# Prompt softmax token by token with its row maximum, and four output gate groups set between the last units

## The chip, the cores and the metric

One Trainium2 chip, 8 NeuronCores. Every core runs the same program on one of the 8 prompt sequences (2048 tokens) and on 16 of the 128 sample sequences (4 tokens each); nothing passes between the cores. The metric is the device time of one launch in microseconds, that of the slowest core, as the median of several runs.

## The reference, cut to what matters

One layer of a hybrid decoder. A combined projection gives retention q/k/v/gate, the input of a convolution branch, the memory queries and three gate logits per channel. The change touches branch C, cross-attention of the prompt into 256 memory tokens, and the gate of that branch:

```python
s = einsum('blhd,bnhd->bhln', q, mem_k) * (256 ** -0.5)
p = softmax(s, axis=-1)                      # over the 256 memory tokens, 4 heads of 256
o = einsum('bhln,bnhd->blhd', p, mem_v)
gates = sigmoid(gate_logits).reshape(B, L, 3, 1024)
merged = gates[:, :, 0] * ret_out + gates[:, :, 1] * conv_out + gates[:, :, 2] * xa_out
x = x + merged @ w_out
```

After it comes the feed-forward part, `x + relu(RMSNorm(x) @ w_up)^2 @ w_down`, and a final RMSNorm. The samples (decode) run the same layer with states and memory caches of their own.

## The kernel before, in words

**Tiles and stages.** The 2048 prompt tokens are done as two tiles (`u` = 0, 1) of NT = 1024 tokens, each 8 chunks (`c`) of 128 tokens and two halves (`hf`) of 512. A tile passes through GLU and convolution, then for each pair of heads `j` q, k, v, g with retention and the first gate s0, then the stages of this change: **qx** (memory queries, two weight blocks j of 4 column groups m and 2 halves), the scores, and **s2** (the third gate's logits, token-major, `token_group`) together with **ox** (probabilities times values). Then s1 with co (second gate and convolution output), the output projection, and the feed-forward part, which is over half of the tile's time.

**Who does what.** The order of each engine's work is written out by hand, one program per engine, tied together by counting semaphores (`Count`: `hit` raises, `at` is awaited). TensorE fills PSUM banks, which `bank` hands out in a ring: 8 banks, but 6 in tile 0's stages here, since two hold sample sums. An allocation waits until what was last in that bank has been evicted by the engine named at its allocation. VectorE copies the query groups out (L1897, `qxT`), ScalarE takes Exp of the scores (L1397, `eT`), Sigmoid of the s2 groups (L1406, a ring of four rows `ta`). VectorE takes the reciprocal of the denominator (L1910; `vaug` carries a column of ones, so the 257th column of an ox product is the sum of the exponentials) and multiplies ox by it and by the gate (L1917, a ring of four rows `td`). GpSimd adds the result to `merged` (L2213) and issues the weight loads (`loads`), which wait for the last matmul on the block that had the slot.

**The scores before.** They are computed transposed, memory tokens on partitions: for each head, memory half n and token half one bank of 128x512, two matmuls (L956). Exp has no maximum and writes `eT`, which is then the stationary operand of ox (L991). Scores of heads 0 and 1 stand between the groups of the second qx block, those of heads 2 and 3 in a burst behind it; then for each c one s2 group and two ox products.

**Samples.** In tile 0 pieces of the sample work stand between the groups, at places listed in `STATE_IT` (`samples_at(it)`, called by every engine's program): a state piece reads a retention state cast to bf16 by ScalarE (L1143, one place earlier), gives it to TensorE (L556, L568) and VectorE updates it (L1554). SyncE's queue stores the state back and loads the next (L2283, L2275). In the qx stage the pieces stand at slots 1, 4, 8, 11, 14 of 16 (-15 to -2), then at c = 1, 4, 7 and on.

The queues that issue DMAs here are SyncE's and GpSimd's.

Of the kernel before, what the change touches and what calls it, by code (L numbers as in the profile page):

```python
# [8 lines left out]
BF16 = dt.bfloat16  # L9
AF = mybir.ActivationFunctionType  # L10
ALU = mybir.AluOpType
# [6 lines left out]
NT = 1024  # L18
# [104 lines left out]
def program(known):  # L123
# [107 lines left out]
    pT_s = tile("pT_s", [2, 128], BF16, at=td_at + 5632)  # L231
    ta = [tile("ta%d" % i, [512]) for i in range(4)]
# [47 lines left out]
    eT = [tile("eT%d" % h, [2, NT], BF16, at=r_at + 16384 + 4096 * h) for h in range(4)]  # L280
# [182 lines left out]
    def tensor_program(pe):  # L463
# [249 lines left out]
        for u in range(NTILES):  # L713
# [234 lines left out]
            def scores(h, i):  # L948
                n, hf = i // 2, i % 2
                key = P + ("sx", h, n, hf)  # L950
                b, s, v = bank(key, a_out, *key)
                if v:
                    pe.wait_ge(s, v)
                pe.wait_ge(d_out.s, d_out.at(*P, "qx", h // 2, 2 * (h % 2) + 1, hf))
                for e in range(2):
                    ins = pe.matmul(PS[b], kTm[:, 2 * h + e, C(n)], qxT[h // 2][:, 2 * (h % 2) + e, H(hf)], start=e == 0,  # L956
                                    stop=e == 1)
                ins.then_inc(mm.s, mm.hit(*key))

            for j in range(2):  # L960
                blk = P + ("qx", j)
                w = wblock(blk)
                for m in range(4):
                    for hf in range(2):
# [6 lines left out]
                        if j == 1:  # L971
                            scores(m // 2, 2 * (m % 2) + hf)
                        if u == 0:
                            samples_at(8 * j + 2 * m + hf - N_QX)
                if u == 0:
                    s_columns(blk, ("s", "qx", j), (a_out, "s", "qx", j), actS)
            for h in (2, 3):
                for i in range(4):
                    scores(h, i)
            for j in range(2):  # L980
                for c in range(NC):
                    token_group("s2", j, c, (a_out, *P, "s2", j, c))
                    for hh in range(2):
# [5 lines left out]
                        pe.wait_ge(a_out.s, a_out.at(*P, "sx", h, 1, c // 4))  # L989
                        for n in range(2):  # L990
                            ins = pe.matmul(PS[b][:, 0:HD + 1], eT[h][:, n, C(c)], vaug[:, n, h, :], start=n == 0, stop=n == 1)  # L991
# [105 lines left out]
    def scalar_program(act):  # L1097
# [80 lines left out]
        for u in range(NTILES):  # L1178
# [208 lines left out]
            if u == 0:  # L1387
                for n in range(N_QX // 2):
                    samples_at(n - N_QX)
            for h, i in [(h, i) for h in range(NH) for i in range(4)]:  # L1390
                if u == 0 and i == 0 and h % 2 == 0:
                    s_queries(h // 2)
                if u == 0 and h < 2:
                    samples_at(4 * h + i - N_QX // 2)
                key = P + ("sx", h, i // 2, i % 2)
                act.wait_ge(mm.s, mm.at(*key))
                act.activation(eT[h][:, i // 2, H(i % 2)], PS[BANK[key]], AF.Exp, scale=1.0 / 16.0).then_inc(  # L1397
                    a_out.s, a_out.hit(*key))
            for j in range(2):
                for c in range(NC):  # L1400
# [4 lines left out]
                    act.wait_ge(mm.s, mm.at(*key))  # L1405
                    act.activation(t, PS[BANK[key]], AF.Sigmoid).then_inc(a_out.s, a_out.hit(*key))  # L1406
# [73 lines left out]
    def vector_program(dve):  # L1480
# [121 lines left out]
        for u in range(NTILES):  # L1602
# [288 lines left out]

            for j in range(2):
                for m in range(4):
                    for hf in range(2):
                        key = P + ("qx", j, m, hf)
                        dve.wait_ge(mm.s, mm.at(*key))
                        dve.tensor_copy(qxT[j][:, m, H(hf)], PS[BANK[key]]).then_inc(d_out.s, d_out.hit(*key))  # L1897
                        if u == 0:
                            samples_at(8 * j + 2 * m + hf - N_QX)
# [147 lines left out]
    def gpsimd_program(pool):  # L2047
# [27 lines left out]
        def k_load(sq):  # L2075
            if sq < 2:
                pool.wait_ge(mm.s, mm.at("p", 0, "sx", 3, 1, 1))
# [5 lines left out]
        def v_load(sq):  # L2083
            if sq < 2:
                pool.wait_ge(mm.s, mm.at("p", 0, "sx", 3, 1, 1))
# [174 lines left out]
    def sync_program(sp):  # L2260
# [46 lines left out]
        for u in range(NTILES):  # L2307
# [85 lines left out]
            if u:  # L2393
                sp.wait_ge(mm.s, mm.at(*P, "sx", 3, 1, 1))
# [183 lines left out]
```

## Time and profile before

| | |
|---|---|
| time, median of 3 runs | 1605.55 us (1605.03 to 1607.12) |
| profiled execution: its time | 1604.35 us |
| profiled execution: span of the slowest core | 1602.8 us (cores 1592.1 to 1602.8) |
| TensorE busy | 1465.2 us, 91% |
| VectorE, ScalarE, GpSimd busy | 50%, 37%, 35% |
| the stages of the change, slowest core | 366 to 446 us (tile 0), 1172 to 1243 us (tile 1) |

Busy time is the time in which an engine executes instructions; starts are us from the start of the span. A merged line of matmuls ends some 0.17 us later than the next one starts, since they are pipelined: their pace is read from start to start. The chain that ended last is followed back from the last instruction.

### The profile page before, as it was taken

The numbers are of one execution on the slowest core, as the hardware profiler recorded it, in microseconds if no ns is written. First come the engines' busy times: TensorE is split into PE (matmuls) and PEld (weight loads), VectorE is DVE, ScalarE is ACT, GpSimd is POOL, SyncE is SP. The second block draws the span as 40 slices with busy tenths as digits, with TensorE's granted clock in tenths as the row PEclk, the third lists the DMA queues.
The fourth block names the chain that finished last, engine by engine and source line by source line (L and its number), as shares of the span: only waits on it lengthen the run. The fifth ranks groups of instructions, "written<-read, shape, count | busy, mean of one in ns | idle before, by whom it ended". The sixth has DMA issues, their size and how long they took to land.

```text
span 1602.8 us, 28838 instructions; the slowest of 8 cores (1592.1 to 1602.8 us)
## 1 busy us (share of the span) xinstructions
PE 1465.2 (91%) x9526; PEld 756.2 (47%) x9526; DVE 809.4 (50%) x1474; ACT 586.6 (37%) x982; POOL 559.7 (35%) x590
## 2 busy tenths in 40 slices
PE   2899979989998688999979998889999998999998
PEld 1456435544543443445434565454445454444443
DVE  3455676464642443444445355776554235444345
ACT  2222275662421353342443221675734124302102
POOL 2665446460443110111114574467435431000001
PEclk9899999999999898999979999999999999999999
DMA  9577762646888789999967673346355156535422
GB/s 234 97 161 122 116 119 35 130 77 145 169 212 172 174 173 172 180 169 179 165 171 173 151 149 66 69 87 119 54 118 87 29 96 143 84 58 80 64 43 112
DMA packets 168630, 198.59 MB, mean 124 GB/s; under 512 B 7662, under 2 KB 152302, under 8 KB 168314
## 3 DMA queue, kind: packets, MB, share of 16 engines
q0 software_dynamic: 92544, 106.31, 44.2%
q1 hardware_dynamic: 75946, 90.45, 18.7%
q8 instruction: 84, 1.38, 0.3%
q14 instruction: 56, 0.46, 0.1%
HBM read 265.68 MB, written 39.31 MB: 190 GB/s over the span
## 4 chain that ended last, share of the span: by engine, by line
PE 76%; DMA 7%; DVE 6%; issue 5%; ACT 3%; POOL 2%; SPq 0%; DVEq 0%; ACTq 0%; POOLq 0%
PE ps L470 63%; PE ps L750 4%; DMA xin<-xp 3%; DMA wbuf<-w_in 2%; DMA S32s<-sret 2%; DVE td L1740 1%; PE ps L568 1%; PE ps L580 1%; PE ps L956 1%; PE ps L991 1%; POOL ta L2180 1%; PE ps L888 1%; DVE yv L1725 1%; ACT v_bf L1291 1%; DVE xs L1484 1%
## 5 line engine op out<-in xcount | busy, mean ns | idle before, releaser
L470 PE MATMUL ps<-actT,wbuf 128*128 128x512 bf16 x2304 | 527.2, 387 | 14.2 <-DMA wbuf<-w_in 4.7
L470 PE MATMUL ps<-wbuf,actT 128*128 128x512 bf16 x1536 | 355.9, 382 | 12.4 <-ACT ta L1352 3.4
L470 PEld LDWEIGHTS ps<-actT,wbuf 128*128 128x128 bf16 x2304 | 224.9, 99 | 289.8 <-issue 41.6
L470 PE MATMUL ps<-wbuf,rT 128*128 128x512 bf16 x1024 | 232.6, 384 | 3.7 <-ACT e_s L1155 3.6
L470 PEld LDWEIGHTS ps<-wbuf,actT 128*128 128x128 bf16 x1536 | 148.2, 98 | 180.0 <-issue 21.9
L1987 DVE SCALAR_TENSOR_TENSOR rT<-ps,ta 128x512 bf16<-128x512 f32 x128 | 88.6, 692 | 164.4 <-ACT ta L1450 164.4
L470 PEld LDWEIGHTS ps<-wbuf,rT 128*128 128x128 bf16 x1024 | 98.3, 99 | 122.6 <-issue 13.2
L1450 ACT ACTIVATE ta<-ps 128x512 f32<-128x512 f32 x128 | 76.4, 597 | 207.5 <-PE ps L470 207.5
L2114 POOL TENSOR_TENSOR Ab<-wtab,chant 128x1152 bf16<-128x1152 bf16 x64 | 133.8, 2121 | 47.3 <-PE ps L750 35.7
L2007 DVE TENSOR_TENSOR merged<-ps,merged 128x512 f32<-128x512 f32 x128 | 88.1, 690 | 113.9 <-PE ps L470 112.9
L1740 DVE TENSOR_TENSOR td<-ps,cs 128x512 f32<-128x512 f32 x128 | 79.7, 684 | 15.8 <-PE ps L470 10.3
L2058 POOL DMA_DIRECT2D wbuf<-w_dn x16 | 14.1, 883 | 188.9 <-PE ps L470 161.2
L2058 POOL DMA_DIRECT2D wbuf<-w_in x40 | 36.6, 917 | 110.9 <-PE ps L556 48.8
L750 PE MATMUL ps<-up,Ab 128*128 128x256 bf16 x576 | 71.5, 286 | 0.6 <-DVE gns L1666 0.6
L2064 POOL TENSOR_SCALAR sml<-sml 128x1 f32<-128x1 f32 x50 | 13.1, 261 | 165.9 <-ACT xs L1103 127.3
L481 PE MATMUL ps<-ident_b,xs 128*128 128x128 bf16 x272 | 26.3, 255 | 48.5 <-DVE xs L1484 48.4
L1936 DVE TENSOR_TENSOR td<-ps,ta 128x512 f32<-128x512 f32 x32 | 22.1, 692 | 87.8 <-PE ps L470 63.2
L2221 POOL TENSOR_TENSOR mbf<-merged,td 128x512 bf16<-128x512 f32 x32 | 40.6, 1270 | 66.1 <-DVE td L1936 66.0
L750 PEld LDWEIGHTS ps<-up,Ab 128*128 128x128 bf16 x576 | 58.0, 102 | 12.0 <-issue 0.9
L470 PE MATMUL ps<-wbuf,zT 128*128 128x512 bf16 x256 | 61.3, 383 | 0.0
L2180 POOL TENSOR_TENSOR ta<-ta,rowg 128x512 f32<-128x512 f32 x32 | 40.6, 1270 | 56.2 <-ACT ta L1338 30.7
L1617 DVE TENSOR_TENSOR uc<-ps,ta 128x512 bf16<-128x512 f32 x32 | 34.4, 1075 | 50.8 <-ACT ta L1189 50.8
(236 smaller groups left out, 1887.9 us busy)
## 6 DMA issues: line engine op xcount, KB each, us to landing
wbuf<-w_in POOLq DMA_DIRECT2D x40, 1024.0 KB, 13.9
S32s<-sret SPq DMA_DIRECT2D x32, 512.0 KB, 7.3
srs<-S32s SPq DMA_DIRECT2D x32, 512.0 KB, 7.5
wbuf<-w_up POOLq DMA_DIRECT2D x16, 1024.0 KB, 12.4
wbuf<-w_dn POOLq DMA_DIRECT2D x16, 1024.0 KB, 9.8
xin<-xp SPq DMA_DIRECT2D x24, 512.0 KB, 7.5
Kb<-ck POOLq DMA_DIRECT2D x16, 512.0 KB, 10.1
Vb<-cv POOLq DMA_DIRECT2D x16, 512.0 KB, 11.8
```

The source lines that it names most:

```text
L470: ins = pe.matmul(out, lhsT(kc), rhs(kc), start=kc == 0, stop=kc == 7)
L481: ins = pe.transpose(PSB[b][:, C(dc)], x[:, C(dc)], ident_b)
L750: ins = pe.matmul(PS[b][:, gi * NP:(gi + 1) * NP], a[:, 2 * gp + gi, m, :], us_[:, 2 * gp + gi, m:m + NP], start=m == 0, stop=m == MT - 1)
L1450: act.activation(t, PS[BANK[key]], AF.Square).then_inc(a_out.s, a_out.hit(*key))
L1617: dve.tensor_tensor(uc[cc % 2][:, :, hf * 128:(hf + 1) * 128], PS[BANK[key]].rearrange("p (n r) -> p r n", r=PH), t.rearrange("p (n r) -> ...
L1740: dve.tensor_tensor(r, p, t, ALU.mult).then_inc(d_out.s, d_out.hit(*k, i))
L1987: dve.scalar_tensor_tensor(rT[j // 2 % 2][:, j % 2 * 4 + m, H(hf)], PS[BANK[key]], 0.0, tar(key), ALU.is_gt, ALU.mult).then_inc(d_out.s, d ...
L2007: dve.tensor_tensor(x, PS[BANK[key]], x, ALU.add).then_inc(d_out.s, d_out.hit(*key))
L2058: pool.dma_start(out=wbuf[s], in_=wsrc(b), max_dma_last_dim=2048).then_inc(wcast[s].s, wcast[s].hit(b))
L2114: ins = pool.tensor_tensor(Ab[cc % 2][:, gi].rearrange("p m (c k) -> p (m c) k", k=32), wtab[:, g, :].unsqueeze(2).broadcast_to([128, MT * ...
L2180: pool.tensor_tensor(tar(key), tar(key), rowbt[:, H(j)], ALU.mult).then_inc(p_out.s, p_out.hit(*key))
L2221: pool.tensor_tensor(mbf[:, c, H(j)], merged[:, c, H(j)], tdr(key), ALU.add).then_inc(p_out.s, p_out.hit(*key))
```

## The change

- Scores are computed token-major in 16 units `k` (j = k // 8, c = k % 8): four matmuls give 128 tokens x (2 heads x 256 memory tokens) in one bank.
- VectorE (`peak`) takes the maximum over the 256 for both heads and multiplies it by -1/16; ScalarE (`probs`) takes Exp with that as its bias, one activation per head, into a bf16 view of a `td` row; TensorE transposes the row (`probs_T`, four 128x128); ScalarE copies the result into `eT` (`probs_turned`).
- In 16 slots (one qx group each, now halves outermost) unit k's scores stand in slot k+4, its transposes in slot k+6. Units 12 to 15 follow behind slot 15, each with one s2 group (j = 0, c = 0..3) behind its scores.
- Those four s2 groups are copied by VectorE into `ta`; ScalarE takes their Sigmoid later, in place, at the head of the ox loop. For c < 4 of j = 0 the ox loop has no s2 group; units 14 and 15 are transposed at its first two steps.
- ScalarE's `samples_at` now comes after `probs` in a slot.
- Waits for the last old score become waits for unit 15.

```diff
+            def probs_T(k):
+                key = P + ("pT", k)
+                b, s, v = bank(key, a_out, *key)
+                if v:
+                    pe.wait_ge(s, v)
+                pe.wait_ge(a_out.s, a_out.at(*P, "px", k))
+                for i in range(4):
+                    ins = pe.transpose(PSB[b][:, C(i)], td_b[row_of.get(("td", P + ("px", k)), 0)][:, C(i)], ident_b)
+                ins.then_inc(mm.s, mm.hit(*key))
...
+                        if slot >= 6:
+                            probs_T(slot - 6)
+                        if slot >= 4:
+                            scores(slot - 4)
...
-            for h in (2, 3):
-                for i in range(4):
-                    scores(h, i)
+            for k in range(12, 16):
+                probs_T(k - 2)
+                scores(k)
+                token_group("s2", 0, k - 12, (d_out, *P, "s2", 0, k - 12))
             for j in range(2):
                 for c in range(NC):
-                    token_group("s2", j, c, (a_out, *P, "s2", j, c))
+                    if j or c >= 4:
+                        token_group("s2", j, c, (a_out, *P, "s2", j, c))
+                    if j == 0 and c < 2:
+                        probs_T(14 + c)
...
+            for slot in range(16):
+                if slot >= 6:
+                    probs_turned(slot - 6)
+                if slot >= 4:
+                    probs(slot - 4)
+                if u == 0:
+                    samples_at(slot - N_QX)
+                    if slot % 8 == 7:
+                        s_queries(slot // 8)
...
+                    if j == 0 and c < 4:
+                        act.wait_ge(d_out.s, d_out.at(*key))
+                        act.activation(t, t, AF.Sigmoid).then_inc(a_out.s, a_out.hit(*key))
...
+            def peak(k):
+                t, s, v = row("td", P + ("px", k), mm, *P, "pT", k)
+                dve.wait_ge(s, v)
+                dve.wait_ge(mm.s, mm.at(*P, "sx", k))
+                mx = sml[:, 44 + 2 * (k % 2):46 + 2 * (k % 2)]
+                dve.tensor_reduce(mx, PS[BANK[P + ("sx", k)]].rearrange("p (h n) -> p h n", h=2), mybir.AxisListType.X,
+                                  ALU.max).then_inc(d_norm.s, d_norm.hit(*P, "mx", k))
...
+                dve.tensor_scalar(sml[:, 48 + 2 * (k % 2):50 + 2 * (k % 2)], mx, -1.0 / 16.0, None, ALU.mult).then_inc(
+                    d_norm.s, d_norm.hit(*P, "nm", k))
...
+            for k in range(12, 16):
+                peak(k)
+                key = P + ("s2", 0, k - 12)
+                dve.wait_ge(mm.s, mm.at(*key))
+                dve.tensor_copy(tar(key), PS[BANK[key]]).then_inc(d_out.s, d_out.hit(*key))
```

## Rows read from the trace of the kernel before

**Rows 1.** The page: busy time of TensorE; the chain that ended last, by engine.
```profile
PE 1465.2 (91%) x9526; PEld 756.2 (47%) x9526; DVE 809.4 (50%) x1474; ACT 586.6 (37%) x982; POOL 559.7 (35%) x590
PE 76%; DMA 7%; DVE 6%; issue 5%; ACT 3%; POOL 2%; SPq 0%; DVEq 0%; ACTq 0%; POOLq 0%
```

**Rows 2.** Windows of both stages: stretch, length, busy by engine, clock, DMA share.
```profile
366.00:446.00 80.00, 79.55 (x537) 41.80 (x535) 46.22 (x110) 29.60 (x45) 21.73 (x18) 1.00 0.78 171
1172.00:1243.00 71.00, 71.00 (x411) 35.77 (x409) 34.79 (x91) 24.78 (x41) 27.85 (x26) 1.00 0.61 116
```

**Rows 3.** Timeline, tile 0, ScalarE and TensorE: start, duration, instruction, idle before it.
```profile
386.93 1.05 ACT L1143 ACTIVATE Sbfs<-S32s 128x1024 bf16<-128x1024 f32 x1
...
388.33 1.89 PE L470 MATMUL ps<-actT,wbuf 128*128 128x512 bf16 x8
390.06 0.59 PE L956 MATMUL ps<-qxT,kTm 128*128 128x512 bf16 x2
390.49 0.34 PE L556 MATMUL ps<-qTs,Sbfs 128*128 128x4 bf16 x8
...
410.11 0.34 PE L556 MATMUL ps<-qTs,Sbfs 128*128 128x4 bf16 x8 [0.45 <-ACT Sbfs L1143]
```

**Rows 4.** Timeline, tile 0 after the stages: SyncE's queue, ScalarE, TensorE.
```profile
492.92 0.57 SPq L2275 DMA_DIRECT2D S32s<-sret  x1
...
505.77 1.06 ACT L1143 ACTIVATE Sbfs<-S32s 128x1024 bf16<-128x1024 f32 x1 [8.75 <-DMA S32s<-sret]
...
506.97 0.35 PE L556 MATMUL ps<-qTs,Sbfs 128*128 128x4 bf16 x8 [5.46 <-ACT Sbfs L1143]
...
548.30 1.01 PE L481 MATMUL ps<-ident_b,xs 128*128 128x128 bf16 x8 [11.24 <-DVE xs L1484]
```

**Rows 5.** Timeline, TensorE in the retention stage: 128-column transposes, 256-column matmuls.
```profile
312.12 0.40 PE L851 MATMUL ps<-ident_b,kT 128*128 128x128 bf16 x4
312.35 0.39 PE L859 MATMUL ps<-qT,kT 128*128 128x128 bf16 x4
...
319.96 0.60 PE L888 MATMUL ps<-v_bf,kt 128*128 128x256 bf16 x4
320.39 3.62 PE L470 MATMUL ps<-wbuf,actT 128*128 128x512 bf16 x16
```

**Rows 6.** Timeline, VectorE: query copy, 256-column maximum and its factor, gated ox.
```profile
390.33 0.69 DVE L1897 CAST qxT<-ps 128x512 bf16<-128x512 f32 x1 [1.47 <-PE ps L470]
...
591.68 0.41 DVE L1560 TENSOR_REDUCE sml<-ps 128x1 f32<-128x256 f32 x1
592.20 0.15 DVE L1563 TENSOR_SCALAR sml<-sml 128x1 f32<-128x1 f32 x1
...
1210.68 0.88 DVE L1917 SCALAR_TENSOR_TENSOR td<-ps,sml,ta 128x256 f32<-128x256 f32 x2 [1.43 <-ACT ta L1406]
```

**Rows 7.** Timeline, ScalarE: two scaled activations; table loads; sigmoid.
```profile
207.09 0.82 ACT L1291 ACTIVATE v_bf<-ps,cvt 128x256 bf16<-128x256 f32 x2
...
576.33 1.28 ACT L1155 ACT_TABLE_LOAD   x1
...
1208.62 1.28 ACT L1406 ACT_TABLE_LOAD   x1 [0.65 <-PE ps L470]
1209.91 0.60 ACT L1406 ACTIVATE ta<-ps 128x512 f32<-128x512 f32 x1
```

**Rows 8.** TensorE after idle time: timeline, and the window of 161 us.
```profile
161.18 1.43 PE L470 MATMUL ps<-actT,wbuf 128*128 128x512 bf16 x4 [2.48 <-ACT ps L1246]
161.00:165.00 4.00, 3.82 (x11) 0.58 1.07 206
832.13 3.57 PE L470 MATMUL ps<-wbuf,rT 128*128 128x512 bf16 x8 [3.57 <-ACT e_s L1155]
```

**Rows 9.** DMA issues, 366 to 446 us: KB each, median us to landing.
```profile
wbuf<-w_co POOLq DMA_DIRECT2D x1, 1024.0 KB, 22.2
```

More of the change, by code:

```diff
@@ L231, in program @@
     pT_s = tile("pT_s", [2, 128], BF16, at=td_at + 5632)
+    td_b = [t.bitcast(BF16)[:, 0:512] for t in td]
     ta = [tile("ta%d" % i, [512]) for i in range(4)]
@@ L279, in program @@
     qxT = [tile("qxT%d" % j, [4, NT], BF16, at=r_at + 8192 * j) for j in range(2)]
-    eT = [tile("eT%d" % h, [2, NT], BF16, at=r_at + 16384 + 4096 * h) for h in range(4)]
+    eT = tile("eT", [NH, 2, NT], BF16, at=r_at + 16384)
     rT1 = tile("rT1", [8, NT], BF16, at=r_at + 16384)
@@ L962, in tensor_program @@
                 w = wblock(blk)
-                for m in range(4):
-                    for hf in range(2):
+                for hf in range(2):
+                    for m in range(4):
+                        slot = 8 * j + 4 * hf + m
                         key = P + ("qx", j, m, hf)
@@ L1385, in s_queries, with probs, probs_turned @@
                     a_out.s, a_out.hit(*key))
[L1387 to L1395, printed above, removed]
+            def probs(k):
+                key = P + ("px", k)
+                p = td_b[row_of.get(("td", key), 0)]
+                act.wait_ge(d_norm.s, d_norm.at(*P, "nm", k))
+                for hh in range(2):
+                    q = 48 + 2 * (k % 2) + hh
+                    ins = act.activation(p[:, hh * NMEM:(hh + 1) * NMEM], PS[BANK[P + ("sx", k)]][:, hh * NMEM:(hh + 1) * NMEM],
+                                         AF.Exp, scale=1.0 / 16.0, bias=sml[:, q:q + 1])
+                ins.then_inc(a_out.s, a_out.hit(*key))
+            def probs_turned(k):
+                j, c = divmod(k, NC)
+                key = P + ("pT", k)
                 act.wait_ge(mm.s, mm.at(*key))
-                act.activation(eT[h][:, i // 2, H(i % 2)], PS[BANK[key]], AF.Exp, scale=1.0 / 16.0).then_inc(
+                act.activation(eT[:, 2 * j:2 * j + 2, :, C(c)],
+                               PSB[BANK[key]][:, 0:512].rearrange("p (h n t) -> p h n t", h=2, n=2), AF.Copy).then_inc(
                     a_out.s, a_out.hit(*key))
+            for slot in range(16):
[4 more added lines that the diff above has]
+                if u == 0:
+                    samples_at(slot - N_QX)
+                    if slot % 8 == 7:
+                        s_queries(slot // 8)
+            for k in range(12, 16):
+                probs_turned(k - 2)
+                probs(k)
+            probs_turned(14)
+            probs_turned(15)
             for j in range(2):
```

48 lines of the change are left out of this document (28 added, 20 removed).

## The prediction

> **What bounds the kernel now.** I read the page first: TensorE is busy 91% of the span and carries 76% of the chain that ended last, the next engine (VectorE) is at 50% [rows 1]. What adds TensorE work, or makes it wait, is paid in full unless a stage already waits for something else. So I then read the two stages that the diff touches, one in each token tile, by windows: in 366 to 446 us (tile 0) and 1172 to 1243 us (tile 1) TensorE is busy 150.55 of 151 us at a granted clock of 1.00 [rows 2]. Nothing hides extra TensorE work here. The only wait in either stage is 0.45 us for a state cast [rows 3]. Last I read what follows in tile 0, since a later stall could take up a delay: TensorE waits 5.46 us at 507 us and 11.24 us at 548 us [rows 4].
>
> **TensorE work.** The scores keep their moving columns: 32 matmuls of 512 per tile become 64 of 256. Four matmuls of 256 take from 319.96 to 320.39, 0.43 us, and two of 512 take 390.06 to 390.49, 0.43 us [rows 3, 5]: no change. New are 16 groups of four 128-column transposes per tile. Such a group takes 312.12 to 312.35, some 0.22 us, with no gap to the next matmul [rows 5]. 32 groups x 0.22 = **+7.0 us**. (The Trainium skill, TensorE: Matmul & The Clock Gate, section Back-to-back issue gap, has about 81 ns per matmul of 128 columns with its weight load. The trace shows 0.22/4 = 55 ns. By the page the 128 transposes would cost 10.4 us, the sum 3.3 us more.)
>
> **The chain per unit in the steady slots.** Between scores(k) and probs_T(k), TensorE issues two weight groups of 1.73 (388.33 to 390.06), one scores and one transpose group: 3.46 + 0.43 + 0.22 = 4.1 us. The chain is: 0.27 until VectorE starts (TensorE moves on at 390.06, the CAST starts at 390.33), the maximum over 512 columns 0.69 (between the 0.41 of the 256-column reduce and the 0.69 of every 512-column VectorE operation; I take the upper), 0.11 + 0.15 for the -1/16 multiply, 0.15 to ScalarE, 0.82 for two 256-column activations with a pointer operand, 0.15 back: 2.34 us [rows 3, 6, 7]. Even with the Exp table load of 1.28 at k=0 it fits into 4.1. VectorE has room: 0.61 + 0.95 of 2.4 us. After slot 15 the pieces between are one s2 group, one transpose and one scores group, 1.73 + 0.43 + 0.22 = 2.38 for probs_T(11), then more: I take 0.1 us of stall a tile, and 0.5 if the reduce or exp is slower.
>
> **State pieces in tile 0.** Until now ScalarE casts the state for slots 11 and 14 ahead of that slot's exp (386.93, used at 390.49) [rows 3]. Now the cast stands behind probs of the slot before: it ends 2.19 + 1.05 us after scores, TensorE can go on 0.15 later (3.39), but gets there after 1.73 + 0.22 + 0.43 = 2.38. That is 1.0 us in slots 11 and 14; at slot 8 the sample columns that TensorE does first cover it. **+1.9 us**. Queued behind the cast is only the next probs_turned, which has a slot to spare.
>
> **The end of the units, tile 1.** The four copies put s2 groups between the last units, but then ox of c=0..3 runs without any group between, and nobody has taken a sigmoid yet. Time 0 is the end of scores(15) on TensorE: s2 group to 1.73, probs_T(14) 1.95, ox pair 2.39, probs_T(15) 2.61, pairs c=1, c=2 to 3.49, half of c=3 to 3.71. The ring has 8 PSUM banks; the tenth allocation from probs_T(14) is the bank of ox(0,0). ScalarE meanwhile: probs_turned(15) starts 2.88, ends 3.48 (0.60), table load to 4.76, sigmoid of c=0 to 5.36; VectorE starts 0.17 later and frees the bank after one half of a 0.88 pair, 6.0; TensorE goes on at 6.15 [rows 6, 7]. Stall 2.4, and 0.2 more for the second bank: with the 0.1 above, 2.7 us. In the kernel before the same table load sat at 1208.62 beside a weight group with all eight banks free and cost nothing; its cover is gone. From both sides: 2.1 if the handovers between the engines (0.27, 0.17, 0.15) cost nothing, 3.1 if the sigmoid from SBUF takes the 1.05 of a 1024-column activation [rows 3].
>
> **The end, tile 0.** Here samples_at(1) stands after pair c=1 and the cast for it after the first sigmoid: 5.26 + 1.05 + 0.15 = 6.46 us against TensorE at 3.05: stall 3.4. With six banks the following pairs wait some tenths for VectorE, say 0.3; the 0.45 us wait of before goes. **+3.25 us**.
>
> **The clock after such a stall.** After 2.48 us idle at 161.18 four matmuls take 1.43, half speed, and 161 to 165 us was granted 0.58; after 3.57 idle at 832.13 eight take 3.57 instead of 1.73 [rows 8]. The level is 1.2 instead of 2.4 GHz for some us. I add 1.7 in tile 1 (idle 2.4, close to the first row: 0.42 of 4 us) and 2.3 in tile 0 (1.84 in the first eight of the second row, and an estimated half more of a group): **+4.0 us**, bounds 0 (the clock stays) and 6 (two groups at half speed in each).
>
> **What costs nothing.** The K and V loads and the xts load wait for scores(15) in place of the last old score: GpSimd's own order puts the first K load into the co stage, and xts is read in the out stage, both behind the whole s2 loop. The weight loads for s1 and co now wait for a later ox pair; from there to s1 there are 12 groups x 1.73, 12 pairs x 0.44 and state pieces, over 26 us, against 22.2 us to landing [rows 9]; without that cover they would cost the difference.
>
> **Sum.** 7.0 + 1.9 + 2.7 + 3.25 + 4.0 = 18.9 us on the profiled 1602.8 span; with the 1.55 between span and its time of 1604.35, 1623.2. The median of the runs is 1.2 above the profiled one, and the later waits may give back about a microsecond. **Forecast 1623 us.**
> (The Trainium skill, ScalarE: Activation LUTs, section What ACT_TABLE_LOAD costs, counts 1.28 us plus 1.38 us of drain for each switch. In the trace a load begins at 576.33 with no idle time ahead of it, and at 1208.62 it takes 1.28 and the sigmoid follows at 1209.91 [rows 7]: no drain. By the page both end stalls grow by 1.38 and the sum by 2.8.)
>
> **Rivals.** (1) The later waits of tile 0 swallow its delay. The wait at 507 us, with a half clock behind it like that of 832 us, is 5.46 + 1.8 = 7.3 us. For it: it ends with a DMA. Against: that load is issued at 492.92 in step with TensorE's progress (behind the state store of that moment) and has landed 12.8 us later (the cast at 505.77), so it moves along [rows 4]. It gives 1623 - 7 = 1616. (2) More than I count: ScalarE or VectorE late in most slots, or the clock falls in slots 11 and 14 too, 1.8 each, and state loads collide with weight loads that now issue closer to them: +4 to +10, 1630. (The Trainium skill, the same TensorE page, section A second HAM failure mode, says that short idling between groups through cycling banks makes the clock swing. In this trace the 0.45 us before 410.11 left the stage at a full grant.) (3) The other side: faster. Tile 0's stage is 11 to 12 us longer and its DMA queues, busy 0.78 of 366 to 446 [rows 2], get ahead; if the waits of 5.46 and 11.24 us and 1.8 us of half clock behind each go altogether (20.3), it ends at 1603. It decides only if both go, past 18.9 us; since both are issued by progress I hold it unlikely. (4) The change does nothing measurable: the same with only most of it returned.
>
> **How the numbers follow.** The worked case 0.58, its own range 1618 to 1628 (clock term 0 to 6, stalls 0.6 less to 0.4 more in each tile). Rival 1 0.20, rival 2 0.12, rival 4 0.05, rival 3 0.05. 0.2% of the time, 3.2 us, is about what can be told from no change. Range for 8 in 10: from rival 1 with part of the clock term gone, 1611, to rival 2's middle, 1631. Faster 0.05, same 0.05, slower 0.90.
>
> **What would show it.** After: 128 transposes of 55 ns in two groups of 64; in tile 1 one TensorE wait of about 2.4 us for VectorE's td just behind the third ox pair, with half-speed matmuls behind it; in tile 0 about 1 us for Sbfs before slots 11 and 14, 3.4 us before the state piece of c=1; one table load each directly behind the last transposed copy; the waits for xs and Sbfs after 446 us unchanged in length. I am wrong if those later waits shrink, if the steady slots stall, or if the clock stays full.

## The result, and the profile after

The changed kernel takes 1631.51 us (median of 4 runs, 1630.34 to 1635.08), the kernel before, run beside it, 1605.55. The ratio is 1.0162, 95% interval 1.0142 to 1.0181: slower by 26.0 us. In some executions the cores of one die run some per cent longer at a lower granted clock; medians and ratios here leave such executions out, and of a profile with such a die only the other die's cores are read. Forecast were 1623 and 1611 to 1631, so the direction was right, the size was about 70% of what came, and the time lies half a microsecond outside the range.

The page of after: first the span of the slowest core (core 2; core 1 was the slowest before), then busy time, share and instructions of each engine.

```profile
span 1630.8 us, 29431 instructions; the slowest of 8 cores (1613.5 to 1630.8 us)
PE 1465.5 (90%) x9561; PEld 768.9 (47%) x9718; DVE 840.1 (52%) x1546; ACT 612.3 (38%) x1046; POOL 560.3 (34%) x590
```

Against [rows 1], VectorE has 31 us more work and ScalarE 26, TensorE's busy time has not moved although 192 matmuls were added (PEld, the weight loads, has all of them: 9718 against 9526; 157 matmul records are missing in this trace), and the span is longer. A busy time with missing records cannot carry the comparison, so from here on I go by the moments at which TensorE starts a stretch.

The eight cores don't reach the change at the same moment: the first sample matmul of tile 0's attention stage begins between 355 and 365 us, and the slowest core (2) is the one that began last. What spreads them I did not trace. So I took the stretches on every core and averaged. In such a table a "stage" runs from one TensorE landmark to the next; the "q stage" runs from the last block of convolution matmuls (`up,Ab`) to the first transposes of the retention. In us, before absolute, the others as the difference to it:

```
                        first  tile 0     to the    tile 1   tile 1     tile 1     end of all
                        360us  attention  next q    q stage  retention  attention  (mean of 8)
before (lengths)        360.5  84.7       529.1     56.7     134.0      75.9       -
after                   +0.3   +11.5      +0.5      +5.3     -1.1       +8.2       +24.0
```

"To the next q" is everything between the end of tile 0's attention stage (446 us) and that block (979 us); the stretches after tile 1's attention sum to -0.7. So there are three places: the two attention stages that the diff edits (+19.7) and, not on my list, the q stage of tile 1 (+5.3), whose code the diff doesn't touch.

The two attention stages first. The waits of TensorE in tile 0 on core 2 (timeline: start, duration, instruction, in brackets the idle time before it and who ended it), with the matmuls behind the last one:

```profile
398.02 0.34 PE L557 MATMUL ps<-qTs,Sbfs 128*128 128x4 bf16 x8 [0.78 <-ACT Sbfs L1162]
...
406.95 0.34 PE L557 MATMUL ps<-qTs,Sbfs 128*128 128x4 bf16 x8 [0.78 <-ACT Sbfs L1162]
...
425.42 0.35 PE L557 MATMUL ps<-qTs,Sbfs 128*128 128x4 bf16 x8 [3.19 <-ACT Sbfs L1162]
...
428.36 3.30 PE L471 MATMUL ps<-wbuf,actT 128*128 128x512 bf16 x8
431.50 0.60 PE L1010 MATMUL ps<-vaug,eT 128*128 128x257 bf16 x4
431.94 0.34 PE L557 MATMUL ps<-qTs,Sbfs 128*128 128x4 bf16 x8
```

These are the forecast waits: two state casts in slots 11 and 14 (0.78 each, counted 1.0), then the cast behind the first sigmoid (3.19, counted 3.4), and behind it matmuls at about half speed: the group of eight takes 3.14 from start to start, against 1.73 in [rows 3]. From 425.42 to the next state piece at 431.94 it is 6.52 us. By the starts of the same pieces in the kernel before (0.27 and 0.54 for the sample matmuls, 0.44 for a pair, 1.73 for a group) it would be 3.86. So the half clock costs 2.7 here (granted 0.52 from 425.4 to 431.4 us), and 2.7 to 3.1 on each of the eight cores, 2.8 on the mean. Tile 1, same core:

```profile
1201.85 0.60 PE L958 MATMUL ps<-kTm,qxT 128*128 128x256 bf16 x4 [0.92 <-DVE qxT L1954]
...
1238.98 1.37 PE L1010 MATMUL ps<-vaug,eT 128*128 128x257 bf16 x10
1242.68 0.38 PE L1010 MATMUL ps<-vaug,eT 128*128 128x257 bf16 x2 [2.33 <-DVE td L1982]
1242.96 3.00 PE L471 MATMUL ps<-wbuf,actT 128*128 128x512 bf16 x7
```

The 2.33 is the forecast stall (2.4) at the ring's bank, in the middle of pair c=3. What ends it stands on ScalarE and VectorE (first ScalarE, then VectorE):

```profile
1238.57 1.26 ACT L1420 ACTIVATE eT<-ps 128x512 bf16<-128x512 bf16 x2
1239.85 1.28 ACT L1446 ACT_TABLE_LOAD   x1
1241.14 2.19 ACT L1446 ACTIVATE ta<-ta 128x512 f32<-128x512 f32 x4
```

```profile
1241.94 0.88 DVE L1982 SCALAR_TENSOR_TENSOR td<-ps,sml,ta 128x256 f32<-128x256 f32 x2 [2.76 <-ACT ta L1446]
```

The last transposed copy ends, the table load starts at once, the first of the sigmoids now taken from SBUF ends, VectorE starts, and the bank comes free. The chain per unit is short enough too: the maximum over two heads takes 0.69 and its factor 0.17 on VectorE, the two activations 0.84 on ScalarE, and TensorE shows no wait for the transposes' input in either tile.

```profile
1211.88 0.69 DVE L1940 TENSOR_REDUCE sml<-ps 128x2 f32<-128x512 f32 x1
1212.74 0.17 DVE L1945 TENSOR_SCALAR sml<-sml 128x2 f32<-128x2 f32 x1 [0.17 <-DVE sml L1940]
```

```profile
1213.30 0.84 ACT L1412 ACTIVATE td<-ps,sml 128x256 bf16<-128x256 f32 x2 [1.27 <-DVE sml L1945]
```

Now the third place. Core 2 of after, the wait in the q stage and the window behind it (stretch, length, TensorE busy, granted clock, DMA share, GB/s); then the VectorE operation it waits for:

```profile
1006.05 16.45 PE L471 MATMUL ps<-actT,wbuf 128*128 128x512 bf16 x62 [5.24 <-DVE yvs L1762]
```

```profile
1005.00:1011.00 6.00, 4.95 (x12) 0.50 0.38 63
```

```profile
1004.84 0.68 DVE L1762 TENSOR_TENSOR yvs<-ps,cvp 128x512 f32<-128x512 f32 x1
```

Before (core 1), the same two, and the first of the matmuls (`accS`) that follow the q groups:

```profile
990.73 10.52 PE L470 MATMUL ps<-actT,wbuf 128*128 128x512 bf16 x48 [1.41 <-DVE yvs L1719]
1001.09 1.03 PE L908 MATMUL ps<-accS,onesb 128*128 128x256 f32 x4
```

```profile
989.90 0.68 DVE L1719 TENSOR_TENSOR yvs<-ps,cvp 128x512 f32<-128x512 f32 x1
```

The wait was 1.41 and is 5.24, and half clock follows. The program text at this place is the same. What differs is the number of PSUM banks handed out before it. `bank()` hands them out around a ring; the change takes 16 more per tile (one for each unit's transposed probabilities). In this stage of tile 1 the ring has seven banks, and bank 6 is one of them although it still holds the samples' convolution sums until VectorE's last copy `yvs`. 16 mod 7 is 2, so the group that gets bank 6 is now two groups earlier: two groups less of work before the wait, 2 x 1.73 = 3.5 of the 3.8 us by which it is longer (it ends with `yvs`, wherever TensorE stands). The rest is the half clock behind it. From the end of the wait to `accS` it is 10.36 us for 48 matmuls on all eight cores of before, 0.216 each; in after it is 64 matmuls (62 of them in core 2's trace), which would take 13.8 and take 15.4 to 16.8, 2.0 more on the mean. Together that is +5.5. The last convolution block, which stands ahead of all this and behind a wait of 4.0 us for GpSimd, differs by itself: 6.4 to 6.7 us in before, 5.1 to 6.8 in after.

### The profile page after: what moved, and what is told of

Its sections match the earlier page's. It is cut to its first block, busy times and chain, and to the rows that moved or that the text cites. A ratio compares the mean times of both kernels' runs of the same rounds, so it can differ in the third digit from the quotient of the medians.

```text
span 1630.8 us, 29431 instructions; the slowest of 8 cores (1613.5 to 1630.8 us)
## 1 busy us (share of the span) xinstructions
PE 1465.5 (90%) x9561; PEld 768.9 (47%) x9718; DVE 840.1 (52%) x1546; ACT 612.3 (38%) x1046; POOL 560.3 (34%) x590
## 3 DMA queue, kind: packets, MB, share of 16 engines
q8 instruction: 86, 1.41, 0.4%
## 4 chain that ended last, share of the span: by engine, by line
PE 71%; DMA 10%; issue 6%; DVE 6%; ACT 4%; POOL 2%; SPq 1%; DVEq 0%; ACTq 0%; POOLq 0%
PE ps L471 59%; PE ps L751 4%; DMA S32s<-sret 3%; DMA xin<-xp 3%; DMA wbuf<-w_in 2%; DMA zc<-scr_z 1%; PE ps L569 1%; DVE td L1783 1%; PE ps L581 1%; PE ps L958 1%; POOL ta L2245 1%; PE ps L889 1%; ACT zT L1296 1%; PE ps L1010 1%; DVE xs L1527 1%
## 5 line engine op out<-in xcount | busy, mean ns | idle before, releaser
L471 PE MATMUL ps<-actT,wbuf 128*128 128x512 bf16 x2236 | 518.1, 387 | 25.0 <-DMA wbuf<-w_in 5.9
L471 PE MATMUL ps<-wbuf,actT 128*128 128x512 bf16 x1482 | 351.7, 385 | 14.2 <-ACT ta L1371 3.5
L471 PE MATMUL ps<-wbuf,rT 128*128 128x512 bf16 x994 | 228.6, 384 | 5.6 <-ACT e_s L1174 3.4
L2052 DVE SCALAR_TENSOR_TENSOR rT<-ps,ta 128x512 bf16<-128x512 f32 x128 | 88.5, 692 | 162.3 <-ACT ta L1493 162.3
L2001 DVE TENSOR_TENSOR td<-ps,ta 128x512 f32<-128x512 f32 x32 | 22.1, 692 | 87.2 <-PE ps L471 62.4
L751 PEld LDWEIGHTS ps<-up,Ab 128*128 128x128 bf16 x576 | 57.6, 101 | 11.5 <-issue 0.9
```

What stands on the lines that cost most here:

```text
L471: ins = pe.matmul(out, lhsT(kc), rhs(kc), start=kc == 0, stop=kc == 7)
L751: ins = pe.matmul(PS[b][:, gi * NP:(gi + 1) * NP], a[:, 2 * gp + gi, m, :], us_[:, 2 * gp + gi, m:m + NP], start=m == 0, stop=m == MT - 1)
L2052: dve.scalar_tensor_tensor(rT[j // 2 % 2][:, j % 2 * 4 + m, H(hf)], PS[BANK[key]], 0.0, tar(key), ALU.is_gt, ALU.mult).then_inc(d_out.s, d ...
```

## The experiments

Each ratio is against runs of the kernel before on the same chip, with its 95% interval. The table of stretches for the runs made to settle the three places (us, mean of 8 cores, difference to before):

```
                        first  tile 0     tile 1   tile 1     tile 1     end of all
                        360us  attention  q stage  retention  attention  (mean)
after                   +0.3   +11.5      +5.3     -1.1       +8.2       +24.0
a0  (after again)       +0.1   +11.7      +4.9     -0.7       +8.0       +24.7
e1  (phase back)        +1.2   +12.0      -1.0     -0.3       +8.8       +22.1
e1b (phase back again)  +0.6   +11.9      -0.5     -0.3       +8.8       +21.7
e2  (before, phase on)  +1.1    +1.3      +5.0     -0.5       -0.0        +5.5
e11 (before, one back)  +2.6    +1.8      -1.8     +0.6       +0.0        +2.1
e3  (cast first)        -0.3    +9.1      +5.3     -0.9       +8.2       +20.2
```

The stretch from tile 0's attention to the q stage is left out of this table; it adds +0.5 in after, +1.1 in a0, +1.9 and +1.6 in e1 and e1b, and -0.6 to -0.8 in the last three. The +1.3 and +1.8 of e2 and e11 in tile 0's attention stage are no noise either. On all eight cores the first s1 group, which closes that stage, stands behind a wait of 1.05 us (e2, here core 3) and 1.45 us (e11, core 1) that before does not have:

```profile
451.29 1.89 PE L470 MATMUL ps<-wbuf,actT 128*128 128x512 bf16 x8 [1.05 <-DVE td L1919]
```

```profile
455.70 1.89 PE L470 MATMUL ps<-wbuf,actT 128*128 128x512 bf16 x8 [1.45 <-DVE td L1919]
```

Both edits move the counter just ahead of this group, and the ring has six banks there. +16 is two back modulo 6, -1 is one back: the group gets the bank of the last ox product but one, or of the last, which VectorE has not read out yet. -16 (e1) is two on, -17 (e8) one on, and these have no such wait. That leaves 0.3 and 0.4 us between executions.

**e1, the phase alone undone.** The changed kernel, and between the attention stage of tile 0 and the next stage:

```
+            if u == 0:
+                ring["i"] += -16
```

> The changed kernel, with the PSUM ring's counter set back by 16 at the end of tile 0's attention stage (the change takes 16 banks more per tile, one for each transposed unit, so that every later allocation falls on another bank; in tile 1's q stage the ring has seven banks, and bank 6 still holds the samples' convolution sums). Theory A (bank phase): the TensorE wait for VectorE's yvs at the head of tile 1's q stage goes from 5.2 us back to 1.4 us and the half clock behind it goes; conv1 to first scores 5 to 6 us shorter on every core, time 1631.5 - 6 = 1625 us. Theory B (VectorE itself is late there, or the DMAs are, whatever the bank): the wait stays at 5 us and the time at 1631.

1631.36 us, ratio 1.0157 (1.012 to 1.0194). The q stage is back to its old length (1.0 below before, 0.7 of which is the convolution block), and from the end of the wait to `accS` it is 10.36 us on all eight cores, as in before. The wait is 1.41 (core 3 of e1b, which is this kernel once more):

```profile
1007.79 10.52 PE L471 MATMUL ps<-actT,wbuf 128*128 128x512 bf16 x48 [1.41 <-DVE yvs L1764]
```

The stretch did what was expected, the time of the slowest core did not show it: its span was 1629.8, while cores 5 and 7 were at 1610.2 and 1611.3, 3 to 5 below after. The time is a maximum over eight cores that start their first attention up to 12 us apart.

**e2, the phase alone done.** The kernel before with `ring["i"] += 16` at the same place, nothing else.

> The kernel before, with nothing but the ring's counter set on by 16 at the same place. No instruction is added or changed. Theory A: the wait for yvs in tile 1 becomes 5.2 instead of 1.4 us, with half clock behind it: 1606.3 + 6 = 1612 us. Theory B: nothing changes, 1606 us.

1611.84 us, ratio 1.0038 (1.0019 to 1.0056), so 5.2 us over the median beside it (1606.67) and outside the noise: an edit that adds no instruction. The row (core 3):

```profile
996.80 15.66 PE L470 MATMUL ps<-actT,wbuf 128*128 128x512 bf16 x64 [4.86 <-DVE yvs L1721]
```

With e1 this shows the cause: the bank's place in the ring gives +5.0 in the q stage where nothing else is changed, and putting it back takes 6.3 away where everything else is. (The 5.2 of the time also holds the 1.05 in tile 0.)

**e4, the four groups back between the pairs**, no copies by VectorE, sigmoids from PSUM:

```
                 scores(k)
-                token_group("s2", 0, k - 12, (d_out, *P, "s2", 0, k - 12))
...
-                    if j or c >= 4:
-                        token_group("s2", j, c, (a_out, *P, "s2", j, c))
+                    token_group("s2", j, c, (a_out, *P, "s2", j, c))
```

> The changed kernel without the four s2 groups between units 12 to 15 and without VectorE's copies: all eight groups of j=0 stand in the ox loop again and ScalarE takes their sigmoid from PSUM. Theory A (chain of 2.34 us per unit, ScalarE needing 0.84 + 0.60 us per unit): units 12 to 15 now stall TensorE by about 5 us per tile, the stall at the third ox pair (2.3 us) and the 3.2 us wait for the state cast go with their half clock; net between 0 and +4 us, 1632 to 1635 us. Rival: the burst of ox pairs costs more than the bare units, -4 us, 1627 us.

1637.96 us, ratio 1.0205 (1.0178 to 1.0232): worse by 6.4 us than after, more than expected. The two attention stages are +13.0 and +11.5. Core 3, tile 1: three waits for the exp'd probabilities, and the stall by the table load is still there:

```profile
1238.98 0.38 PE L969 MATMUL ps<-ident_b,td 128*128 128x128 bf16 x4 [1.34 <-ACT td L1410]
1240.20 0.38 PE L969 MATMUL ps<-ident_b,td 128*128 128x128 bf16 x4 [0.37 <-ACT td L1410]
1242.05 0.38 PE L969 MATMUL ps<-ident_b,td 128*128 128x128 bf16 x4 [1.02 <-ACT td L1410]
...
1249.97 1.89 PE L471 MATMUL ps<-wbuf,actT 128*128 128x512 bf16 x8 [2.31 <-ACT ta L1443]
```

The four groups between the units are worth 3.3 us in tile 1 (1.5 in tile 0), for the most part by their cover. That the table load has no cover of its own is another matter, and this version doesn't mend it.

**e5, the later groups spread** (c=4 to 7 ahead of pairs 0, 1, 3 and 5 instead of 4 to 7; both last transposes now stand ahead of pair 0, with group 4 between them, in lines not shown).

```
+                    elif c in (0, 1, 3, 5):
+                        g = {0: 4, 1: 5, 3: 6, 5: 7}[c]
+                        token_group("s2", 0, g, (a_out, *P, "s2", 0, g))
```

> The changed kernel with the four remaining s2 groups of j=0 (c=4 to 7) placed ahead of the ox pairs c=0, 1, 3 and 5, so that two weight groups (3.46 us) stand beside the last two transposed copies, the table load and the first sigmoid. Theory A: the waits of 2.3 us (tile 1) and 3.2 us (tile 0) at the end of the units and the half clock behind them (about 2 us each) go: -8 to -9 us, 1623 us. Rival (VectorE's ox work is the bound of the j=0 half, the wait only moves behind pair 2): -2 us or less, 1630 us.

1637.13 us, ratio 1.0189 (1.0167 to 1.0211): the expectation of a gain failed. Core 1, first tile 0, then tile 1:

```profile
426.50 0.59 PE L1015 MATMUL ps<-vaug,eT 128*128 128x257 bf16 x2 [4.43 <-ACT ta L1454]
```

```profile
1240.89 0.38 PE L1015 MATMUL ps<-vaug,eT 128*128 128x257 bf16 x2 [2.10 <-ACT ta L1454]
```

The releaser is now ScalarE's sigmoid and not VectorE: group 4 took a bank that only the fifth sigmoid frees, and the sigmoids stand in order behind the table load. A group that is filled in as cover takes a bank; the ring comes round to it before the cover has been used up. In tile 1 the stall is hardly shorter (2.10 for 2.33), and the stage is 0.4 us shorter on cores of the same clock; tile 0's is 2.3 us longer than in after (+13.8).

**a0 and e1b, after and the phase back once more**, both on another chip, to see which comparison holds.

> The changed kernel as it is, on the same chip as the next three, since e1's time (1632.9 us) and its trace (wait for yvs back to 1.4 us, that stretch 6.5 us shorter on the mean of the cores) disagree with the changed kernel's 1631.5 us from another chip. Theory A (the stretch counts in full, the chips differ): 1634 us or more here, e1 5 us below it. Rival (the gain of the stretch is lost to a later one or to the slowest core's luck): as e1, 1632 us.

> e1 once more, beside the changed kernel on one chip. Theory A: 5 us below the changed kernel, both in the median and in the mean end of the cores. Rival: no difference over 1 us.

a0: 1632.18 us, ratio 1.0157 (1.0122 to 1.0193). e1b: 1629.75 (two runs), ratio 1.0139 (1.0106 to 1.0173). By cores: a0 repeats the stretches of after within 0.6 us, e1b those of e1 within 0.7; its cores end on the mean 3.0 us earlier than a0's. 5.4 of the q stage come back, 0.2 and 0.8 are lost in the two attention stages, and the rest is spread over the other stretches, each under 0.6 us. The 0.8 is the half clock behind tile 1's stall, which six of e1b's cores have and two of a0's (see e9). The intervals of the times overlap, those two kernels can't be told apart by them.

**e8, phase back and the end mended**: ring moved by -17; in the slots the state cast ahead of the probabilities; groups 4 and 5 behind `probs_T(15)`, group 6 behind pair 2, group 7 behind pair 4.

```
+            if u == 0:
+                ring["i"] += -17
...
+                        for g in {0: (4, 5), 2: (6,), 4: (7,)}.get(c, ()):
+                            token_group("s2", 0, g, (a_out, *P, "s2", 0, g))
```

> The changed kernel with three edits: the ring set back by 17 after tile 0 (so that bank 6 is met last in tile 1's q stage, one group later still than before); ScalarE's state casts ahead of probs in the slots; and the s2 groups c=4, 5 behind probs_T(15), c=6 behind ox pair 2, c=7 behind pair 4. Theory A: in tile 1 the stretch of the q stage is 6.4 + 1.4 us shorter than in the changed kernel and the 2.3 us wait at the third pair goes with its half clock (-3 us); in tile 0 the two waits of 0.78 us go, the 3.2 us wait shrinks to about 1 us without half clock (-5 us). Together about -15 us against the changed kernel: 1617 us; what stays over the kernel before is the transposes' 7 us and 2 to 3 us. Rival: waits move to the state pieces or to later pairs, 1624 us or more.

1627.78 us (four runs, 1620.8 to 1644.94), ratio 1.016 (1.0039 to 1.0281): the interval is too wide to decide anything on its distance to after. By stretches it is +10.1 and +4.9 in the attention stages, -2.0 in the q stage, and its cores end 10.0 us ahead of a0's on the mean, still 14.7 behind before's. Core 3, tile 0 and then the only wait over 0.5 us in tile 1's stage:

```profile
425.79 0.38 PE L1010 MATMUL ps<-vaug,eT 128*128 128x257 bf16 x2 [2.17 <-ACT ta L1457]
...
443.06 0.34 PE L557 MATMUL ps<-qTs,Sbfs 128*128 128x4 bf16 x8 [1.29 <-ACT Sbfs L1169]
...
453.61 0.34 PE L557 MATMUL ps<-qTs,Sbfs 128*128 128x4 bf16 x8 [3.05 <-ACT Sbfs L1169]
```

```profile
1194.79 0.60 PE L958 MATMUL ps<-kTm,qxT 128*128 128x256 bf16 x4 [0.90 <-DVE qxT L1962]
```

Tile 1 is mended: what is left of its +4.9 is mostly transposes (3.5) and the 0.9. Tile 0 keeps a stall. Waits for state pieces like the last two rows stand on cores 0, 3 and 4, whose stage takes 97.3 to 98.3 us; the other five take 92.2 to 93.2. On core 3 the later of the two casts itself waits for the load of its state:

```profile
452.41 1.06 ACT L1169 ACTIVATE Sbfs<-S32s 128x1024 bf16<-128x1024 f32 x1 [3.77 <-DMA S32s<-sret]
```

Single cores of a0, e1, e1b and e3 have such waits too (0.7 to 2.7 us), so part of what tile 0's stage differs by between executions is these.

**e11, the kernel before with the ring one back** (`ring["i"] += -1`), which should take away even the 1.41.

> The kernel before with the ring set back by one after tile 0, so that bank 6 is met one group later in tile 1's q stage. Theory A: the wait of 1.41 us for yvs goes, nothing else changes: -1.4 us in that stretch on every core, which the time of 1606 us can hardly show (ratio 0.999). Rival: the wait is not the bank's and stays.

1610.21 us, ratio 0.9986 (0.993 to 1.0043). The wait is gone on all eight cores: TensorE runs on over the copy of `yvs`, which starts at 999.29 (core 1, TensorE; the row has no wait). The stretch is 1.8 us shorter, 0.4 of which is the convolution block. The 1.45 us that the same edit costs in tile 0's ring of six, which was not expected, takes this back, and no version here is shown faster than the kernel before.

```profile
995.09 13.98 PE L470 MATMUL ps<-actT,wbuf 128*128 128x512 bf16 x64
```

The last four have too few runs for a ratio, so only their profiles are used.

**e3, the cast first in the slots**: `samples_at` ahead of `probs` on ScalarE, as in the kernel before.

```
+                if u == 0:
+                    samples_at(slot - N_QX)
                 if slot >= 4:
                     probs(slot - 4)
```

> The changed kernel with ScalarE's samples_at ahead of probs in the 16 slots, as the kernel before had it. Read by the length of tile 0's attention stretch (first sample matmul of the stage to the first co group; before 84.7, changed 96.1 to 96.3 us on the mean of the cores). Theory A (the cast stands behind probs): the two waits of 0.78 us for Sbfs in slots 11 and 14 go, -1.6 us, 94.6 us. Rival: probs gets late by the cast and the wait moves to the transposes, 96.2 us.

Both waits of 0.78 are gone and the stall at the end stays (core 2; it is the only wait over 0.15 us between 385 and 435):

```profile
423.38 0.34 PE L557 MATMUL ps<-qTs,Sbfs 128*128 128x4 bf16 x8 [3.18 <-ACT Sbfs L1162]
```

The stage is 2.4 us shorter than after's on the mean of the cores (3.0 by the typical core) where 1.6 was the sum of the waits. The rest is clock: behind the wait of 3.18 the stretch to the next state piece is 1.7 us over its 3.86 on all eight cores, where after has 2.7 to 3.1 (core 2 was granted 0.72 in the 6 us from 423.4, against 0.52 in after). Three cores have later waits for a state piece, up to 2.71, which bring the mean down.

**e6, every transpose twice** (64 more per tile):

```
-                for i in range(4):
+                for i in (0, 1, 2, 3, 0, 1, 2, 3):
```

> The changed kernel with each unit's four transposes issued twice into the same bank (64 more per tile). Theory A (55 ns each, nothing hides them): each attention stretch 3.5 us longer, tile 0 99.7 us, tile 1's 8.1 us over the kernel before becomes 11.6. Rival (81 ns each): 5.2 us longer each. Rival (hidden in the waits): under 1 us.

Tile 1's stage takes 86.8 us on four cores and 88.3 to 88.5 on the other four, against 83.5 and 85.1 in after (what parts the two is told under e9): 3.3 us longer, 52 ns for each of 64 (forecast 55, which gives 3.5). In the rows (core 0) eight of them take 1207.17 to 1207.62, 56 ns each, with the next matmul directly behind:

```profile
1207.17 0.61 PE L969 MATMUL ps<-ident_b,td 128*128 128x128 bf16 x8
1207.62 0.60 PE L958 MATMUL ps<-kTm,qxT 128*128 128x256 bf16 x4
```

At 81 ns it would have been 5.2 us per tile (estimate from the Trainium skill, TensorE: Matmul & The Clock Gate, section Back-to-back issue gap); the trace disagrees for transposes by one identity. In tile 0 the added TensorE work shortened the two casts' waits from 0.78 to 0.56; the stage as a whole is +16.1, since three of its cores have later waits for state pieces, up to 2.3 us.

**e9, the waits filled with work**: behind the wait for the probabilities of pair 1 (tile 0; 14 matmuls of 512) and of pair 3 (tile 1; 10), matmuls into the same bank that the pair's own then overwrite.

> The changed kernel with matmuls that compute nothing used in the two end waits: in tile 0 fourteen of 512 columns into ox(1,1)'s bank ahead of its own product (3.0 us at full speed), in tile 1 ten into ox(0,3)'s bank (2.2 us). Their results are overwritten. Theory A (the clock falls after such an idle time and costs about 2 us in tile 0 and 0 to 1.7 in tile 1, by core): the matmuls fit into the waits and the half speed goes: tile 0 -2 us, tile 1 -1 us on the mean of the cores. Rival (the slow matmuls behind the waits are not the clock's): +0.2 us or more in each.

The profile is read on cores 4 to 7 (granted 0.965 to 0.970). The clock stays full (core 6, tile 0 and then tile 1, 1.89 for eight behind the filled stall; both stretches were granted 1.00):

```profile
413.45 3.18 PE L1012 MATMUL ps<-wbuf,actT 128*128 128x512 bf16 x14
...
416.91 0.34 PE L557 MATMUL ps<-qTs,Sbfs 128*128 128x4 bf16 x8
```

```profile
1228.48 2.32 PE L1012 MATMUL ps<-wbuf,actT 128*128 128x512 bf16 x9
...
1231.35 1.89 PE L471 MATMUL ps<-wbuf,actT 128*128 128x512 bf16 x8
```

Tile 1's stage is 83.5 us on all four cores. In after it is 85.1, 84.9 and 85.1 on cores 0 to 2 and 83.4 to 83.5 on cores 3 to 7. So the half clock costs 1.6 us where it comes, as I had put it (1.7), but it comes on three cores of eight (e5: 84.8 and 84.7 on three cores, 83.1 on the rest). The same two lengths part the cores of the other runs with this stall: half clock on two cores in a0, three in e3, six in e1 and six in e1b, 20 of 40 with after's. So four cores of four at full clock behind a filled stall fit the account and can be chance too (one in 16, if each core has one chance in two). Core 4 of after shows the same 2.33 us of idle time without the half clock:

```profile
1238.41 0.38 PE L1010 MATMUL ps<-vaug,eT 128*128 128x257 bf16 x2 [2.33 <-DVE td L1982]
1238.70 1.89 PE L471 MATMUL ps<-wbuf,actT 128*128 128x512 bf16 x7
```

In tile 0, where the half clock stands behind the stall on all eight cores of after, a0, e1 and e1b, it is gone on this core: from the state piece at 416.91 to the next it is 4.94 us against 6.52 above, and of the 1.08 over 3.86 two new waits for VectorE (0.32 and 0.46) are the most. The length of the stage is not clean: three of the four cores get a new wait of 1.3 to 3.1 us for a state piece, and only core 6 (94.7, against 95.7 for the shortest of after) is without.

**e7, the maximum taken twice** (a second reduce of 0.69 in each unit, the second waiting for the first).

> The changed kernel with VectorE's maximum taken twice per unit, one after the other (0.69 + 0.17 us more on each unit's chain). Theory A (a unit's chain has 1.7 us of slack in the slots, none in the last ones and none before a state cast): the slots do not stall in tile 1; in tile 0 slots 11 and 14 wait 0.86 us more each; at the end the table load comes up to 0.9 us later: tile 0 +2.5 us, tile 1 +1 us. Rival (VectorE is the bound of the slots): +0.86 us in each of 16 slots, +10 us a tile.

Tile 1's stage is 3.3 us over after's on the mean, more than expected for my account and less than for the rival. It takes 87.2 to 87.4 us on every core. On core 0 TensorE now waits at the first unit, where ScalarE also loads the exp table, and twice near the end; behind the stall at the bank five matmuls take 2.34 us:

```profile
1236.99 0.38 PE L969 MATMUL ps<-ident_b,td 128*128 128x128 bf16 x4 [0.34 <-ACT td L1412]
...
1259.93 0.38 PE L969 MATMUL ps<-ident_b,td 128*128 128x128 bf16 x4 [0.63 <-ACT td L1412]
...
1271.31 0.38 PE L969 MATMUL ps<-ident_b,td 128*128 128x128 bf16 x4 [1.00 <-ACT td L1412]
1275.24 0.38 PE L1010 MATMUL ps<-vaug,eT 128*128 128x257 bf16 x2 [2.32 <-DVE td L1985]
1276.64 2.34 PE L471 MATMUL ps<-wbuf,actT 128*128 128x512 bf16 x5 [0.22 <-DVE td L1985]
```

The three waits make 1.97; with 83.5 for a core at full clock and 1.6 for the half clock that is 87.1, nearly the whole stage. The slots between take the extra 0.7 us without a wait. So the slack per unit that I worked out (4.1 against 2.3 us) is there in the steady slots and is thin at both ends. In tile 0 the state casts queue behind it as well, with waits of 1.50, 1.93 and 1.57 where after has two of 0.78; that stage is 6.1 us over after's on the mean, where 2.5 was expected, part of it by later waits for state pieces on four cores.

## Why the prediction was wrong, by its steps

Right in direction and near in most terms, wrong by one term that was not in the sum.

- **What costs nothing: failed.** That step looked for effects outside the two stages in DMA loads alone. The change also hands out 16 more banks per tile, and where the ring comes to stand afterwards is an input of every later stage that shares it. In the q stage of tile 1 this cost 5.3 us per core in after (4.9 in a0, 5.0 in e2), and taking it back returned 5.4 to 6.3. With it the sum would have been about 24 and the forecast 1628 us, 3 us under what was measured.
- **TensorE work: right.** The regrouped scores cost nothing that shows, the transposes 52 to 56 ns each against 55; +7.0 stands.
- **The chain per unit: right in the main.** No wait in the steady slots of after. The predicted 0.1 to 0.5 us after slot 15 did not come; tile 1 has instead one wait of 0.92 for VectorE's copy of the query (`qxT`) at unit 0, which I had not looked for: VectorE is late there from the retention stage before: its first five copies run without a gap from 1199.23 to 1202.30 us (core 2), and in the kernel before they do too, but no scores stood so early. e7 shows that the slack at both ends is small.
- **State pieces in tile 0: right, a little high.** 1.56 for 1.9; in e3 both waits are gone.
- **The ends: right.** 2.33 for 2.4 and 3.19 for 3.4 (the 5.26 in that sum should be the 5.36 of tile 1's working, which makes it 3.5), with the table load directly behind the last copy. Nothing was lost to a drain (ScalarE's rows above), so the 2.8 us that the Trainium skill's page (ScalarE: Activation LUTs, What ACT_TABLE_LOAD costs) would have added did not come: between the last copy's end (1239.83) and the first sigmoid (1241.14) stand the 1.28 of the load and 0.03 us.
- **The clock: 4.0 counted, 3.4 measured, otherwise divided.** In tile 0 it was 2.8 on the mean and came on every core, for 2.3. In tile 1 it was 1.6 where it came, for 1.7, but on three cores of eight, so 0.6 on the mean.
- **The sum over the stages that I counted**: 11.0 and 7.9 were forecast, 11.5 and 8.2 were measured. In tile 0 the named terms of after make 3.5 + 1.6 + 2.7 (3.19 less the 0.45 of before) + 2.8 = 10.6, with 0.9 unassigned. In tile 1 they make 3.5 + 2.33 + 0.92 + 0.6 = 7.4, with 0.8 unassigned.
- **The rivals.** Rivals 1 and 3 fell: from the end of tile 0's attention stage to the q stage the stretches are 0.5 us longer in sum, so the later waits took nothing up. The view of waits grouped by kind, over the whole execution (us in all, count, the longest; core 2): the waits for `xs`, with that of [rows 4] as the longest, were 48.4, 18 and 11.2 before (core 1), those for `Sbfs` 13.9, 5 and 5.7; of the 5.3 by which the second has grown the two stages show 4.3 (0.78 + 0.78 + 3.19, less 0.45).

```profile
PE ps L482 <- DVE xs L1527: 46.8, 17, 11.4
...
PE ps L557 <- ACT Sbfs L1162: 19.2, 8, 6.3
PE ps L471 <- DVE yvs L1762: 5.2, 1, 5.2
```

  Rival 2 had the right number, +4 to +10, for the wrong reasons: ScalarE and VectorE were in time in the slots, the waits of 0.78 had full speed behind them, and in after no state piece of the stage waited for its load. Its 1630 would have passed for a hit that explained nothing.

What stays open: which part of the difference between +24.0 (mean of the cores) and +26.0 (medians of the runs), or +28 between the slowest cores of the two profiles, is chance of the starts; the 0.9 and 0.8 us of the two attention stages; and why one stall of 2.33 us is followed by half clock on one core and not on the next.

## What to carry to other kernels

When a change adds or removes allocations of a shared ring, work out where the ring stands at the start of each later stage, modulo that stage's number of banks, and look for the bank there that frees last; here this was worth three quarters of what 128 transposes cost. A phase is one number, but it counts in every ring on the same counter: one back freed the stage with seven banks and cost 1.45 us in the one with six. (By the arithmetic, +6 is one back modulo 7 and none modulo 6; no run tried it.) Cover for a table load must not itself hold a bank that only the work behind that load frees. And where the time is the maximum over cores with unequal starts, compare the lengths of the same stretch on every core: an effect of 5 us that stands in all eight traces did not show in the time of one slowest core.

## What the runs showed of the hardware

- The same idle time of 2.33 us in the same stage was followed by half clock on cores 0 to 2 and by full clock on cores 3 to 7 of one execution; where it came it cost 1.6 us. Over the five runs with this stall it came on 20 cores of 40. After 2.10 us in e5 it was three cores of eight, after the small waits and 2.32 us in e7 the length of the stage fits it on all eight. A stall of this size costs itself and, on some of the cores, the clock.
- Behind the 3.18 us stall of tile 0 it came on all eight cores of after and cost 2.7 to 3.1 us; behind the same stall in e3, 1.7 us on all eight.
- Behind the 5.24 us wait at 1006 us the window of 6 us was granted 0.50 of the full clock.
- Stages with unchanged instructions repeat closely: tile 1's attention in e2 and e11 is within 0.1 us of before's on every core, and tile 0's within 0.4 on the mean once the bank wait of each edit is taken off. A block of 36 convolution matmuls behind a 4.0 us wait takes 5.1 us on one core and 6.8 on another of one execution (after, cores 2 and 3, granted 0.79 and 0.59).
